# The causal mask of stick-breaking attention: a TensorE product into the logits, or a GpSimd selection on the sigmoid

**Profiler page.** How to read it: one execution, slowest core, us unless ns; L and a number is a source line. 1 busy time by engine, 2 the same in 40 slices (tenths; PEclk the granted TensorE clock), 3 DMA queues, 4 the chain that set the end, 5 groups by cost and what they waited for, 6 DMA issues and landing times. The chain is left out here.

```text
span 4182.4 us, 65670 instructions
## 1 busy us (share of the span) xinstructions
PE 3629.4 (87%) x27514; PEld 3030.1 (72%) x27514; DVE 1984.3 (47%) x2072; ACT 995.8 (24%) x1465; POOL 1083.1 (26%) x586
## 2 busy tenths in 40 slices
PE   8981766787888799999989996888988899999998
PEld 7981654577655388888869993444486589999998
DVE  3119555452351288888872115666623532322233
ACT  2013222221240211111111014555512421111111
POOL 1215221121010077778762100000010112222221
PEclk9995887879998899999999998999999999999999
DMA  3110000002315677777752126768724011111111
GB/s 125 46 29 6 8 5 7 8 5 81 131 40 211 227 249 244 245 239 250 241 176 78 41 67 250 271 260 308 262 81 151 21 46 46 46 46 48 49 46 61
DMA packets 323646, 496.76 MB, mean 119 GB/s; under 512 B 24206, under 2 KB 219035, under 8 KB 322840
## 3 DMA queue, kind: packets, MB, share of 16 engines
q1 hardware_dynamic: 208256, 423.22, 28.8%
q10 hardware_dynamic: 115096, 69.29, 5.6%
HBM read 465.80 MB, written 26.68 MB: 118 GB/s over the span
## 5 line engine op out<-in xcount | busy, mean ns | idle before, releaser
L602 POOL TENSOR_TENSOR w_lo<-w_raw,w_hi 128x1024 fp32r<-128x1024 f32 (+1 forms) x134 | 315.2, 2352 | 862.9 <-ACT w_hi L654 862.6
L375 POOL TENSOR_TENSOR w_lo<-w_raw,w_hi 128x1024 fp32r<-128x1024 f32 (+1 forms) x74 | 166.9, 2257 | 1385.9 <-ACT w_hi L430 1385.9
L762 PE MATMUL ps<-h_ffn_hi,w_hi 128*128 128x344 f32 (+1 forms) x1760 | 446.1, 351 | 22.8 <-DVE w_lo L602 22.4
L762 PE MATMUL ps<-h_ffn_lo,w_hi 128*128 128x344 f32 (+1 forms) x1760 | 442.3, 349 | 0.0
L762 PE MATMUL ps<-h_ffn_hi,w_lo 128*128 128x344 f32 (+1 forms) x1760 | 441.2, 348 | 0.0
L648 POOL TENSOR_TENSOR k_ring<-k_ring,query_rows 128x1024 f32<-128x1024 f32 x160 | 413.8, 2614 | 61.5 <-DMA k_ring<-in_cache_sb_k 61.2
L654 ACT ACTIVATE w_hi<-w_raw 128x1024 fp32r<-128x1024 f32 (+1 forms) x136 | 140.9, 1036 | 918.0 <-PE ps L762 912.0
L762 PEld LDWEIGHTS ps<-h_ffn_hi,w_hi 128*128 128x128 f32 x1760 | 309.6, 189 | 67.2 <-DVE w_lo L602 23.6
L695 DVE TENSOR_REDUCE cache_logits<-k_ring 128x16 f32<-128x1024 f32 x256 | 303.9, 1218 | 61.3 <-POOL k_ring L648 57.6
L762 PEld LDWEIGHTS ps<-h_ffn_lo,w_hi 128*128 128x128 f32 x1760 | 312.2, 189 | 27.8
L762 PEld LDWEIGHTS ps<-h_ffn_hi,w_lo 128*128 128x128 f32 x1760 | 309.2, 188 | 27.7
(11 more groups left out here) (527 smaller groups left out, 6790.3 us busy)
## 6 DMA issues: line engine op xcount, KB each, us to landing
k_ring<-in_cache_sb_k SPq DMA_DIRECT2D x256, 512.0 KB, 4.7
v_ring<-in_cache_sb_v SPq DMA_DIRECT2D x256, 512.0 KB, 6.2
w_raw<-in_w_ffn_gate ACTq DMA_DIRECT2D x44, 512.0 KB, 4.5
w_raw<-in_w_ffn_up ACTq DMA_DIRECT2D x44, 512.0 KB, 4.0
w_raw<-in_w_ffn_down ACTq DMA_DIRECT2D x40, 512.0 KB, 3.5
w_raw<-in_w_in_ab SPq DMA_DIRECT2D x22, 512.0 KB, 3.8
ahead_w<-in_w_ffn_gate SPq DMA_DIRECT2D x5, 2048.0 KB, 19.7
ahead_w<-in_w_ffn_up SPq DMA_DIRECT2D x5, 2048.0 KB, 19.9
```

The lines of the kernel that those rows point to most:

```text
L375: eng.tensor_tensor(W[m % 2].lo[:, :, :], raw[m % 2][:, :, :], W[m % 2].hi[:, :, :].bitcast(F32), ALU.subtract).then_inc(s.w_low if m >= f ...
L602: eng.tensor_tensor(block_of(W[j % 2].lo, j), block_of(raw[j % 2], j), block_of(W[j % 2].hi, j).bitcast(F32), ALU.subtract).then_inc(s.w_l ...
L762: last = pe.matmul(ps[:, (q % slots) * nb + n, 0:w], wp, xp[:, n * w:(n + 1) * w], start=k == 0 and a == 0, stop=k == kt - 1 and a == 2)
```

**Starting point.**

- time, median of 3 runs (lowest to highest): 4185.45 us (4178.75 to 4189.44)
- the profiled execution's own time: 4184.07 us
- its span in the profile: 4182.4 us
- the stick-breaking attention, by the first and last mask products: about 2536 to 3030 us
- in the window 2533 to 3045 us (512 us): busy PE / DVE / ACT / POOL: 435.83 / 339.79 / 274.31 / 0.00 us
- same window: granted TensorE clock, DMA share: 0.94, 0.71 at 268 GB/s

**Reference program.**

```python
def sb_block(q, k, v, q_pos, k_pos, bias):
    """Stick-breaking weights for one query block: A[t,s] = beta_ts * prod_{s<j<t}(1-beta_tj)."""
    z = (jnp.einsum('bqhd,bkhd->bhqk', q, k, preferred_element_type=jnp.float32) * (SB_HD ** -0.5)
         + bias.astype(jnp.float32)[None, :, None, None])
    mask = k_pos[None, :] < q_pos[:, None]
    log_1m = jnp.where(mask, jax.nn.log_sigmoid(-z), 0.0)
    after = lax.cumsum(log_1m, axis=3, reverse=True) - log_1m
    att = jnp.where(mask, jnp.exp(jax.nn.log_sigmoid(z) + after), 0.0)
    return jnp.einsum('bhqk,bkhd->bqhd', att.astype(v.dtype), v)
```

**Modification.** The product of `blockedb` with the identity, which adds -1e30 above and on the diagonal of the last 128 logit columns, is gone for each of the 64 units and two heads, and each logit piece is signalled as soon as its own product is done. In its place GpSimd selects on the same 128 columns of `beta`, after the sigmoid, and writes 0 where the key is not before the query. VectorE's first operation on a head waits for this selection instead of for the sigmoid.

```diff
@@ phase of the stage @@
-                   "pv_kept", "dve", "cz", "cexp", "clog", "csoft", "ctot", "carg", "catt") as (s, block):
+                   "pv_kept", ("masked", 2), "dve", "cz", "cexp", "clog", "csoft", "ctot", "carg", "catt") as (s, block):
@@ VectorE, cumulate(n) @@
                     for h in two:
-                        dve.wait_ge(s.z_read[h], Z_BASE[n + 1])
+                        dve.wait_ge(s.masked[h], n + 1)
                         if n:
                             dve.wait_ge(s.att[h], n)
                         dve.tensor_scalar(rest[:, h, T - W:T], beta[:, n % 2, h, 0:W], -1.0, 1.0, ALU.mult, ALU.add).then_inc(s.broken[h], 1)
@@ GpSimd, new @@
+            @block.gpsimd
+            def _(pool):
+                for n in range(ND):
+                    W = P * (DUOS[n][1] + 1)
+                    for h in two:
+                        own = beta[:, n % 2, h, W - P:W]
+                        pool.wait_ge(s.z_read[h], Z_BASE[n + 1])
+                        pool.affine_select(out=own, in_=own, compare_op=ALU.is_ge, fill=0.0, base=-1, pattern=[[-1, P]],
+                                           channel_multiplier=1).then_inc(s.masked[h], 1)
@@ TensorE, logits(n) @@
                     for c, w in chunks_of(n):
-                        last = c == chunks_of(n)[-1][0]
                         for h in two:
                             r = slice(64 * h, 64 * h + 64)
                             if Z_BASE[n] + c >= 2:
                                 pe.wait_ge(s.z_read[h], Z_BASE[n] + c - 1)
-                            ins = pe.matmul(z_of(n, c, h, w), QK[r, i, tq * P:(tq + 1) * P], QK[r, DT + i, 512 * c:512 * c + w],
-                                            start=True, stop=not last, skip_group_check=last)
-                            if not last:
-                                ins.then_inc(s.z[h], 1)
-                        if last:
-                            for h in two:
-                                pe.matmul(z_of(n, c, h, w)[:, w - P:w], g.blockedb[:, :], g.identb[:, :], start=False, stop=True,
-                                          skip_group_check=True).then_inc(s.z[h], 1)
+                            pe.matmul(z_of(n, c, h, w), QK[r, i, tq * P:(tq + 1) * P], QK[r, DT + i, 512 * c:512 * c + w],
+                                      start=True, stop=True).then_inc(s.z[h], 1)
```

**After the run.** Change in run time: +0.29%.

The changed kernel takes 4194.15 us (median of 18 runs, 4187.79 to 4206.88) against 4185.09 us for the kernel before (18 runs). The ratio is 1.0029, with a 95% interval of 1.0021 to 1.0038: about 12 us more (the two medians alone lie 9 us apart). The time lies within the predicted range (4165 to 4197 us), but the kernel became slower, where 4 us less had been forecast.

The account below looks back on a forecast made before the run. TensorE, busy 436 of the stick-breaking window's 512 us, was taken to set most of the pace, beside a loop through wide units. 10 us gained less 6 us lost, from 4185 us, gave 4181 us, 8 in 10 between 4165 and 4197.

Parts of the forecast that it names:

- 10 us as gained by the removed products: Stick-breaking stage: removing 128 mask products frees 18.5 us of TensorE's time, of which 8 to 12 us was estimated to return.
- 6 us as lost to the selection's delay: Wide units: up to 13 us of delay from GpSimd's selection, about half given back by the earlier sigmoid.
- the loop of the wide units: Stick-breaking stage: a wide unit's logits, sigmoid, VectorE's three operations, transposes, and only then the logits of the unit two later.
- 8 to 12 us come back: Stick-breaking stage: where TensorE sets the pace, most of the 18.5 us of removed mask products is regained.
- starts earlier by up to half a microsecond: Sigmoid: it waited 27.8 us in 24 places for the mask product, and there starts up to about 0.5 us earlier.
- The selection adds 0.4 to 0.6 us per unit: Between sigmoid and VectorE: one selection per head, 0.29 us each, with two semaphores; narrow units hide the delay.
- 27 x 0.5 = 13 us, of which half comes back: 6 us: Wide units: in about 27 of 32 TensorE already waits, costing up to 13 us; the earlier sigmoid returns about half.
- the 27 waits of TensorE's weight loads: Stick-breaking stage: TensorE's transposes wait for VectorE's weights some 14 to 27 times, read as about 27 wide units.
- 16 units of 1024 columns: Stick-breaking stage: VectorE stands idle 36.5 us for the sigmoid before these units, against 0.4 us over 16 of 256.
- The strongest way to the other side: Selection slower beside VectorE: each wide unit loses 1 us, nothing returns; 32 us against at most 10 gained, 4207 us.

**Why the prediction was wrong.**

**The step that failed.** The prediction took 10 us as gained by the removed products and 6 us as lost to the selection's delay, on the loop of the wide units. Both terms were wrong: the first came to next to nothing, the second to about 20 us, at another place and largely through TensorE's clock (16.6 of the 22.1 us by which the stage grew with the selection added alone went into the same products at a lower clock), for which the prediction had no term.

**The main cause.** The selection delays VectorE's and ScalarE's chain, by 0.53 us in a wide unit (640 to 1024 columns). In most steps of the stage this is absorbed. It comes out where TensorE already stood still for about 2 to 5 us, at the soft weights and column sums of the eight samples; there TensorE idles longer (ten of these waits together took 30.8 us before, 39.4 us after), and after the longer wait its clock stays at the lower of its two levels (1.2 in place of 2.4 GHz) for longer. With the mask product kept and the selection added alone, the kernel took 4201.51 us, ratio 1.0049 (1.0035 to 1.0063); with the product taken away and nothing in its place, 4178.29 us, ratio 0.9993 (0.9980 to 1.0006). The sum of the two, +0.42%, lies near the measured +0.29%, and all of the loss is the selection's.

**An account of the stage.** Call the added idle time of TensorE I, and the added time at half clock H. With the selection added alone the stage grew by 22.1 us (504.9 to 527.0), with I = 5.5 and H = 51.2 us; so a microsecond of half clock cost (22.1 - 5.5) / 51.2 = 0.32 us. With the product gone alone the stage stayed (-0.1 us), with I = 5.5 and H = 20.5; so the products were worth 5.5 + 0.32 x 20.5 + 0.1 = 12.2 us. These two figures then give the whole change, which they were not taken from: 13.7 us of idle time, plus 0.32 x 44.4 = 14.2 us of low clock, less 12.2 us, is 15.7 us; its profile is 15.5 us longer. (Idle and busy time make up the length, so what this tests is TensorE's busy time: 2.0 us more by the account, 1.7 us measured.) These are estimates from single profiles; the same sum gives 7 and 10 us for kernels in which the selection replaced the product only in the eight units that VectorE begins amid a sample's soft weights, or only in the other 56; their stages grew by 6.2 and 11.5 us.
The Trainium skill, in "TensorE: Matmul & The Clock Gate", section "HAM oscillation — how this bites in real kernels", reckons the penalty of throttled time as that time x (1 - 1.2/2.4), half of it. The 0.32 estimated here is less, since TensorE is not busy through all of its time at half clock: it was busy in 52.3 us of that time before, and in 88.4 us with the selection added alone. For these 36.1 us the same 3408 instructions took 16.6 us longer, 0.46 us for each microsecond, near that half.

**Point by point.**

- *"Removed: 18.5 us of TensorE's time; 8 to 12 us come back."* This step failed. With the product gone alone, the gain was there in the 47 steps away from the samples' soft weights (0.21 us in the median, about 8 us in all). But the samples' waits are not set by TensorE: it came to them earlier and waited longer, the eight steps in which a sample's soft weights are begun grew by 7.8 us, and the net was 0.07% of the kernel, not distinguishable from zero. TensorE's being busy 86% of the stage was an average over steps with different limits.
- *"The sigmoid, which waited 27.8 us for the mask product, starts earlier by up to half a microsecond."* It did not for the wide units: from the first logit product to the end of the last sigmoid they took 4.36 us before and 4.40 us after in the mean. The wait only passed from the mask product to the logits (64.1 us for both together before, 62.2 after). Narrow units of 256 to 512 columns gained 0.17 us in the median, but VectorE's idle time before them was small already.
- *"The selection adds 0.4 to 0.6 us per unit."* This was right: 0.53 us on average in the wide units.
- *"It lies on the loop of the 32 wide units, 27 x 0.5 = 13 us, of which half comes back: 6 us."* The place was wrong and the size too small. With the selection added alone the median step away from the samples' soft weights changed by 0.01 us, and TensorE waited for VectorE's weights 16.2 us in all, as before (16.1 us). So the loop had slack to hide most of it: before, the transposes of a wide unit began 1.77 us after its first head's weights were done (median of 32), with the selection added 1.14 us. Of the 21.5 us by which the steps grew, 17.2 us sat in the 16 around the samples' soft weights. The prediction had also misread its rows: the 27 waits of TensorE's weight loads belong to 16 units, 15 of them wide, and its matmuls waited in only 7; and the "16 units of 1024 columns" are eight units of two heads each.
- *What the prediction left out altogether* was the clock. The page of before showed 0.94 in this stage, which is 62.4 us at half speed. With throwaway products (whose results nothing uses) inside those ten waits, no wait shortened, the changed kernel fell from 1.0029 to 0.9987 of the kernel before, about 18 us, and its time at half clock from 106.8 to 55.6 us. So the low clock after the waits is a cost of its own, by the account above about as large as the added idle time (14.2 and 13.7 us).
- *The strongest way to the other side* was a selection that takes longer beside VectorE. It does take longer there, up to 2.38 us, but the longest are in narrow units, whose VectorE work is still to come; in wide units it took at most 0.68 us, and they lost 0.53 us each, not 1 us. The outcome came out on that side for another reason. That the time still fell into the stated range was luck: two wrong terms and a missing one happened to add up to a time only 13 us from the forecast.

**What stays open.** Of the 13.7 us of added idle time, those ten waits hold 8.6 us, and there the two edits add up: 3.8 us with the product gone alone (TensorE arrives earlier), 4.6 us with the selection added alone. The rest is not divided; each edit alone added 5.5 us of idle time to the stage. Of the 6.5 us that still separate the two kernels once both have throwaway products in their waits, part is likely these ten waits themselves, which stay 8.5 us longer in the changed kernel. VectorE was also busy for 5.3 us longer in the stage with the selection (345.12 against 339.79 us); how much of the selection's delay is this, and how much the wait for GpSimd, was not separated. The selection running beside VectorE without VectorE waiting for it was not tried.

**What to carry to other kernels.**

A stage in which an engine is busy 86% of the time can still be paced, at a handful of places, by a chain on other engines; find the steps with the longest waits first, and ask of each change whether it touches the chain that ends there, because time saved in the steps between can be given back at them, as here. For TensorE count such a wait twice: its length, and the low clock behind it (here an estimated 0.3 us for each microsecond at half speed). Where a wait of some microseconds cannot be shortened, throwaway products inside it can pay: they made the kernel before 0.32% faster.

**What the runs showed of the hardware.**

- Behind nearly all of TensorE's long waits at the samples' soft weights the granted clock was at half for some microseconds (one of 2.88 us had none), and a wait that was only a little longer could double that: at one of them, 4.77 us of waiting had 3.4 us at half speed from about its end on before the change, and 5.83 us had 6.8 us after it. In the whole stage the selection alone came with 5.5 us more of idle time and 51 us more at half clock.
- A GpSimd selection of 128x128 f32 took 0.29 us alone, 0.59 us beside VectorE's 1 - beta, and up to 2.38 us beside its scans of 2.28 us; the selections above 1.1 us were all those of narrow units, which come while VectorE works on a wide one. A selection that ran beside a VectorE instruction ended just behind it: 0.09 us after a scan (17 selections) and 0.15 us after a product with the weights (32), in the median. VectorE lost little in turn: its product over 1024 columns took 1246 ns in place of 1211. The Trainium skill says in "SBUF — State Buffer", section "SBUF: two separate sides", that a GpSimd operation and a VectorE instruction in a two-port performance mode, or with two inputs in SBUF, lock a shared pair of ports against each other, and that whichever starts first holds it for the whole instruction. The scan and the product have two such inputs, and these durations agree with that; which mode 1 - beta runs in no trace here tells.
